# Odd layer: the output product's eight parts behind the stick-breaking attention instead of between its heads

## The edit

TensorE now does parts 0 to 5 of the output product one after the other behind the loop over the heads, and then the last two parts, as before. Parts 2 and 3 are split in iteration 4, and parts 4 to 9 in iteration 9; parts 0 and 1 are split ahead of the attention, as before.

```diff
     H = 8
     W = 3 * P
-    PARTS_AT = {1: 0, 2: 1, 3: 2, 4: 3, 7: 4, 8: 5}
-    SPLIT_AT = {0: 3, 1: 4, 3: 5, 4: 6, 5: 7, 6: 8, H + 1: 10}
+    SPLIT_AT = {4: 4, H + 1: 10}
...
         for i in range(H + 2):
             if i < H:
                 scores(i)
-            if i in PARTS_AT:
-                m = PARTS_AT[i]
-                if m == 0:
-                    pe.wait_ge(*lru_ready)
-                elif m == 4:
-                    pe.wait_ge(*k.heads_done.after(2))
-                out.part(pe, m)
             if 1 <= i <= H:
                 suffix(i - 1)
             if i >= 2:
                 values(i - 2)
+        pe.wait_ge(*lru_ready)
+        for m in range(out.parts - 2):
+            if m >= 4:
+                pe.wait_ge(*k.heads_done.after(m // 2))
+            out.part(pe, m)
         pe.wait_ge(*k.heads_done.after(4))
         out.last_parts(pe)
```

## The program it belongs to

```python
def stick_breaking_attention(q, k, v):
    ...
        z = jnp.einsum('bqhd,bkhd->bhqk', q[:, q0:q1], k[:, :q1]).astype(jnp.float32) * scale
        ...
        mask = kpos < qpos
        log_one_minus = jnp.where(mask, jax.nn.log_sigmoid(-z), 0.0)
        suffix = lax.cumsum(log_one_minus, axis=3, reverse=True) - log_one_minus
        log_w = jax.nn.log_sigmoid(z) + suffix
        w = jnp.where(mask, jnp.exp(log_w), 0.0)
        outs.append(jnp.einsum('bhqk,bkhd->bqhd', w.astype(v.dtype), v[:, :q1]))
...
            yc = rg_lru_branch(xr, gr, ...)
            yd = stick_breaking_attention(qd, kd, vd)
            mix = jnp.concatenate([yc, yd], axis=-1) @ od_w_out[o]
        x = layer_norm(ALPHA * x + mix, ln_g[layer, 0], ln_b[layer, 0])
        x = layer_norm(ALPHA * x + swiglu(x, ffn_w13[layer], ffn_w2[layer]), ln_g[layer, 1], ln_b[layer, 1])
```

## Where the time went without the edit

| what | value |
|---|---|
| time, median of 3 runs | 1920.85 us (1918.58 to 1935.26) |
| the profiled execution's own time | 1936.79 us |
| its span | 1935.1 us |
| TensorE busy (PE) | 1814.7 us, 94% |
| VectorE busy (DVE) | 1150.0 us, 59% |
| ScalarE busy (ACT) | 952.8 us, 49% |
| DMA, mean over the span | 147 GB/s |

### One profiled run, no edit

How to read it: one execution, slowest core, us unless ns; L and a number is a source line. 1 busy time by engine, 2 the same in 40 slices (tenths; PEclk the granted TensorE clock), 3 DMA queues, 4 the chain that set the end, 5 groups by cost and what they waited for, 6 DMA issues and landing times. The chain is left out here.

```text
span 1935.1 us, 25833 instructions
## 1 busy us (share of the span) xinstructions
PE 1814.7 (94%) x9487; PEld 1517.1 (78%) x9487; DVE 1150.0 (59%) x1845; ACT 952.8 (49%) x1511; POOL 87.4 (5%) x107
## 2 busy tenths in 40 slices
PE   7969899999779998999998899999999997999999
PEld 7856688888668887888886678888888876678887
DVE  4363466677556657766634447666766634557665
ACT  4442364555655555545542536555545543336544
POOL 0052000000000000000002100000000001110000
PEclk9987999999899999999999999999999997899999
DMA  8410235556135554555642013555555660013652
GB/s 317 146 35 1 88 131 195 192 175 229 62 109 185 182 184 166 166 180 183 244 169 68 1 66 131 195 195 183 177 180 183 242 211 23 1 66 131 195 195 87
DMA packets 215656, 283.99 MB, mean 147 GB/s; under 512 B 9240, under 2 KB 149528, under 8 KB 215576
## 3 DMA queue, kind: packets, MB, share of 16 engines
q1 hardware_dynamic: 215576, 282.93, 43.7%
HBM read 281.81 MB, written 1.09 MB: 146 GB/s over the span
## 5 line engine op out<-in xcount | busy, mean ns | idle before, releaser
L927 PE MATMUL banks<-act_both,ring_hi 128*128 128x512 f32 x2112 | 750.4, 396 | 4.0 <-DVE act_both L570 1.6
L928 PE MATMUL banks<-act_both,ring_lo 128*128 128x256 f32 x2112 | 591.9, 280 | 0.0
L927 PEld LDWEIGHTS banks<-act_both,ring_hi 128*128 128x128 f32 x2112 | 396.8, 188 | 101.8 <-issue 4.1
L928 PEld LDWEIGHTS banks<-act_both,ring_lo 128*128 128x128 f32 x2112 | 396.8, 188 | 5.0
L1043 DVE TENSOR_TENSOR ring_lo<-weight_slots,ring_hi 128x1024 fp32r<-128x1024 f32 x240 | 283.4, 1222 | 61.9 <-ACT ring_hi L998 61.5
L313 DVE TENSOR_TENSOR ring_lo<-weight_slots,ring_hi 128x1024 fp32r<-128x1024 f32 (+3 forms) x150 | 170.8, 1150 | 163.6 <-ACT ring_hi L305 161.3
L998 ACT ACTIVATE ring_hi<-weight_slots 128x1024 fp32r<-128x1024 f32 x240 | 239.2, 1044 | 0.6 <-DMA weight_slots<-in_ffn_w 0.6
L305 ACT ACTIVATE ring_hi<-weight_slots 128x1024 fp32r<-128x1024 f32 (+3 forms) x150 | 146.9, 996 | 154.6 <-PE banks L698 148.5
L1012 ACT ACTIVATE normed<-banks 128x512 f32<-128x512 f32 x132 | 78.9, 598 | 283.8 <-PE banks L928 283.8
L696 PE MATMUL banks<-ffn_down_hi,ffn_hidden_hi 128*128 128x512 f32 x528 | 207.5, 393 | 0.4 <-DVE ffn_down_lo L1048 0.2
L697 PE MATMUL banks<-ffn_down_lo,ffn_hidden_hi 128*128 128x512 f32 x528 | 206.7, 392 | 0.0
(11 more groups left out here) (366 smaller groups left out, 2240.1 us busy)
## 6 DMA issues: line engine op xcount, KB each, us to landing
weight_slots<-in_ffn_w SPq DMA_DIRECT2D x44, 1024.0 KB, 6.7
weight_slots<-in_ffn_w_gate SPq DMA_DIRECT2D x44, 1024.0 KB, 5.4
weight_slots<-in_ffn_w_up SPq DMA_DIRECT2D x44, 1024.0 KB, 8.0
weight_slots<-in_ffn_w_down SPq DMA_DIRECT2D x88, 512.0 KB, 8.4
weight_slots<-in_ffn_w SPq DMA_DIRECT2D x44, 512.0 KB, 8.4
weight_slots<-in_ev_w_in SPq DMA_DIRECT2D x7, 2048.0 KB, 14.1
weight_slots<-in_od_w_in SPq DMA_DIRECT2D x5, 2048.0 KB, 9.3
weight_slots<-in_ab_w_in SPq DMA_DIRECT2D x5, 2048.0 KB, 12.8
```

The costliest lines, as they stand in the source:

```text
L927: pe.matmul(bank, k.hi(n)[:, q, :], k.act_both[:, q], start=q == 0, stop=False, skip_group_check=True)
L928: return pe.matmul(bank[:, 0:S], k.lo(n)[:, q, :], k.act_hi[:, q, :], start=False, stop=q == KD - 1, skip_group_check=True)
```

## On the chip

New time over old: 1.0053, so slower.

The changed kernel takes 1933.44 us (median of 22 runs) against 1921.28 us before (22 runs). The ratio is 1.0053, with a 95% interval of 1.0029 to 1.0076: slower by some 10 us (5.6 to 14.6 us).

A forecast was written before the change was run, and what follows sets the result against it. A TensorE-VectorE loop was taken to bound the heads: 10.6 and 1.5 us gained, 17.2 us paid for six parts behind, 5.1 lost; with 1 us for splits, some 6 us. Forecast 1927 us, 1920 to 1936 in 8 of 10 cases.

The forecast's parts named there:

- The sum of some 6 us: Attention stage of the odd layer: 5.1 us lost plus about 1 us for the splits, 0.3% of the span.
- Without a part in between, a head is bound by a loop: Odd layer's attention: TensorE and VectorE wait on each other, 3.23 us per head, seven steps 22.6 us instead of 33.2.
- the rival: TensorE's clock stays slow over the heads: steps about 5 us apart, 1942 us; 0.08 for slower by over 1%.
- The gain of 1.5 us before the first suffix sums: Start of the heads: without part 0 holding TensorE, the first suffix starts 1.5 us earlier.
- the wait before the last two parts stays: Behind the heads: TensorE's wait ahead of the last two output-product parts was claimed unchanged; no size given.
- No transfer is under way: Odd layer's attention: claimed no transfer runs while TensorE alternates between heads and parts; no size given.
- The two splits at the fifth iteration: Fifth iteration of the heads: two weight splits put together should stretch one head by about 1 us.

## Afterwards

### Why the prediction was right in its sum and wrong in its parts

The main cause of the loss is not that the output product's parts no longer overlap the heads; it is the place that one of them, part 0, had held. It ran in the wait before the first suffix sums and brought TensorE's clock up before the heads began. The measure is the stage from VectorE's last step of the LRU to the start of the output product's last matmul, and a step is the time from one head's suffix sums to the next. With part 0 put back and the splits of weights (ScalarE and VectorE make the high and the low half of a part's weights) kept out of the heads, five parts still stood behind the heads and the stage took 53.01 us, 0.88 us more than before the change (52.13) instead of 6.24. The parts of the 6.24 us are these:

- Part 0's place: 3.68 us, between the kernel with only the splits moved out (56.69 us) and the one that also has part 0 back (53.01). Most of it is the clock: 24 idle matmuls in the wait, with part 0 still behind the heads, brought the change's stage down by 2.51 us, from 58.37 to 55.86, with the granted clock at 1.00 over the heads. The rest, 1.17 us, fits what a part costs in either place: behind the heads it takes 2.82 us, and in the wait it put off the first suffix sums by only 1.53 us (from 4.58 to 6.11 us into the stage in these two kernels).
- The two splits of weights put together between two heads: 1.68 us (58.37 to 56.69 when they were moved behind the heads); the step over them fell from 4.37 to 2.85 us, and the rest of the gain came in the last two parts (6.86 us instead of 7.03).
- Parts 1 to 5 moved behind the heads, and their splits with them: 0.88 us in all, 0.18 each.

The mirror image says the same: with all parts still between the heads and only parts 0 to 3 one iteration later, the stage took 56.37 us, 4.24 more than before.

Point by point:

- The forecast of 1927 us, "a little slower, but within 1%", came true: 1933.44 us, a ratio of 1.0053. The sum of some 6 us for the stage was right as well, 6.24 us.
- "Without a part in between, a head is bound by a loop" of TensorE and VectorE, 3.23 us from head to head: the loop is there, and its length was the step that failed. The row of 3.23 us, between the suffix sums at 537.90 and 541.13 of the kernel before, held a split of weights: VectorE's low half ran from 538.32 to 539.55 and held up the closing of the head to 539.47, though its suffix sums had ended at 539.04. The step just ahead of that row took 2.75 us, and with nothing in the way a step takes 2.85 us (528.30 to 531.16 in the changed kernel, where TensorE still waits 0.92 us for VectorE). By the forecast the loop hid 3.75 us of the five parts in it: their 5 x 2.87 us made the seven steps only 10.6 us longer. The runs showed less than 1 us hidden: with part 0 put back and no split between the heads the seven steps took 19.84 us against 33.15 before, 13.31 less, or 2.66 for each of the five parts moved, and a part behind the heads takes 2.82 us (six of them from 534.30 to 551.20, where the wait of 2.74 us for the last two begins).
- Two errors cancelled, which was luck: the steps were taken as too long, and the low clock was left out of the sum. Seven steps of 3.23 us and 1 us for the splits were forecast as 23.6 us; 23.97 were measured, made of 7 x 2.85 = 19.95, 2.5 for the low clock in the first three steps, and 1.5 for the splits.
- The low clock was only the rival, with all heads some 5 us apart and a time of 1942 us. It came, but for two steps only, of 3.78 and 4.32 us; in the third it was back at 1.00. It was a term of the sum, not an alternative to it.
- The gain of 1.5 us before the first suffix sums was right (1.46).
- That the wait before the last two parts stays was right in number, 2.74 us (2.81 before), and luck as well, since in the changed kernel it has another cause. TensorE had ended the last head's products by 534.4; but ScalarE and VectorE copy the last two heads' output behind the splits of parts 8 and 9, and the split of part 9 had to wait until TensorE had used part 5 and so freed a buffer of the ring (551.24, released by TensorE). So the copy started at 552.20, and TensorE waited for it. That the wait would go if the copy came ahead of these splits is likely from the order of the program, but no run shows it.
- "No transfer is under way" did not hold for the kernel before: from 518.80 to 552.60 its transfers moved 89 GB/s on average, against 1 GB/s over the heads of the changed kernel. No wait of TensorE, VectorE or ScalarE in the stage ended on a transfer, so nothing hung on it.
- The two splits at the fifth iteration were put at about 1 us and cost 1.5 us in the step and 1.68 us in the stage.
- The whole time rose by more than the stage's 6.2 us: by about 10 us (1.0053), and in another set of runs by 16 us (1.0084), where the means of all runs stood only 9.2 us apart. The rest is low-clock time (time at a granted clock of 0.50) in other layers, which differs from run to run. At equal low-clock time, with the stage's own share added back, the change costs 5.8 us. Whether the change makes those stretches longer, and why, stays open.

### What to carry to other kernels

Work put in front of a chain of small steps can earn twice: it fills the wait, and it brings TensorE's clock up for what follows. Before counting a step's time as a dependency loop, look whether other work of the same engine (here a weight split on VectorE) stands in it; what a piece of work costs in the loop is the difference between a step with it and a step without it, in both of which nothing else stands. And where a kernel's own executions scatter by 2%, compare the stage's pieces in the traces and the runs at like clock, not medians alone.

### What the runs showed of the hardware

- After TensorE had been idle for 8.78 to 12.08 us its granted clock was 0.50 (1.2 GHz). Part 0 as the first work had it back at 1.00 after some 4.1 us (514.66 to 518.75 in the kernel before). The heads' small matmuls as the first work had it back only after some 7.2 us (507.19 to 514.40 in the changed kernel), although the profile counts TensorE as busy for 7.08 us of these.
- In the kernel with part 0 alone put back a wait of 1.58 us among the heads was followed by a fall to 0.50 (from 526.4 to 529.8). In the changed kernel and in the one kept busy by idle matmuls the same wait of 1.58 us was followed by none.
- Three 128x512 matmuls of part 0 took 1.28 us from start to start at the low clock, 0.43 us each, and at the high one they took 0.23 us each (from 534.64 on in the changed kernel). The Trainium skill, page "TensorE: Matmul & The Clock Gate", section "Wait — 56ns, not 53.3ns?", gives 426.7 ns and 215.7 ns for matmuls of that width; the trace agrees at the low clock and is about 7% above it at the high one.
- Over the whole kernel one us at the low clock cost 0.43 us of time, by one straight line through 127 runs of the seven kernels. This is an average and does not hold for low-clock time in which TensorE has nothing to do: the idle matmuls took such time away, and at equal low-clock time that kernel stood 7.6 us over the one before, with only 3.73 us more in its stage.
